# Empty expert places skipped, first mixer weights split in the projection with keys loaded by SyncE, hidden rows split between the down chunks

## What was changed

Projection: the tiles of the mixer's first weights and of the token rows are now allocated ahead of the projection and shared with it, so that the first block of the mixer's weights is loaded and split there. All four chunks of w_v are split one after the other, and TensorE waits for them one by one. Mixer: SyncE loads the first query and keys, the first scores come behind eight products, the waits for the stored values move from the projection's end to GpSimd in the mixer, and the store of spare rows is gone. Routing and experts: an empty place gets index 1536, past the bound, so that gather and scatter leave it out, with the gather tile set to zero once; the hidden rows are split between the two down chunks. Last layer norm: the loads of later rows share semaphores in pairs.

```diff
 # projection
+            sp.wait_ge(v_lo_ok, 3)
+            sp.dma_start(w_raw[:, 0, :], a["w_cxb"][0:1, :, :].rearrange("a p n -> p (a n)")).then_inc(w_in[0], 16)
...
+            pool.wait_ge(x_lo_ok, KD + 2)
+            for c in range(2):
+                pool.dma_start(edge_x[c], a["x_edge"][c:c + 1, :].broadcast_to([P, D])).then_inc(edge_x_in, 16)
...
-            for s in range(6):
-                pool.wait_ge(v_stored[s], 16 * len(range(s, nv, 6)))
...
-            v_high(0)
-            v_high(1)
+            for c in range(4):
+                v_high(c)
             copy_out(2 * i + 1, i, 1, 1.0)
-            v_high(2)
-            v_high(3)
+
+            act.wait_ge(w_in[0], 16 * (nblk // 2) + 16)
+            act.wait_ge(w_used, nblk + 2)
+            act.activation(w_hi[:, 0, :], w_raw[:, 0, :], ACT.Copy).then_inc(w_hi_ok, 1)
...
-            pe.wait_ge(v_lo_ok, 4)
...
+                    if j == 0 and k % 2 == 0:
+                        pe.wait_ge(v_lo_ok, k // 2 + 1)
 # mixer
+LATE_AT = {"scores": (8, 18, 28, 37), "norm": (13, 23, 32, 41), "turn": (17, 27, 36, 45), "values": (20, 30, 39, 48)}
 STEP_AT = {"scores": (1, 12, 23, 34), "norm": (6, 17, 28, 39), "turn": (10, 21, 32, 44), "values": (13, 24, 35, 48)}
...
+            sp.dma_start(q[:, :], qk[0:1, :, 0:TILE].rearrange("a p n -> p (a n)")).then_inc(first_q_in, 16)
+            sp.wait_ge(const_ok, 1)
+            rows_0 = KEY_ROWS[0] * GRID
+            sp.dma_start(key[:, 0:rows_0], qk[HP:HP + 1, :, KEY_FIRST[0] * GRID:KEY_FIRST[0] * GRID + rows_0]
+                         .rearrange("a p n -> p (a n)")).then_inc(first_key_in, 16)
+            for at in META_COLS:
+                sp.dma_start(key[:, rows_0 + at:rows_0 + at + NMETA], qk[HP:HP + 1, :, NTOK:NCOL]
+                             .rearrange("a p n -> p (a n)")).then_inc(first_key_in, 16)
...
-            load_query(0, 0)
-            pool.wait_ge(const_ok, 3)
-            load_keys(0, 0)
+            load_bias(0, 0, 0)
+            cut_query(16, 1, first_q_in)
+            for s, v in enumerate(v_stored):
+                pool.wait_ge(v, 16 * len(range(s, NTOK // P + 1, 6)))
...
-            act.dma_start(acc_rows[NTOK:NTOK + P, :], a["x_rows"][0:P, :]).then_inc(h_stored, 16)
-            act.wait_ge(h_stored, NSUB * 32 + 17)
+            act.wait_ge(h_stored, NSUB * 32 + 1)
 # routing
+            link(pool.memset(ahead["xg"][:, :, :], 0.0))
...
-            link(dve.tensor_scalar(code[:, :], second[:, :], 0.0, None, ALU.max))
+
+            link(dve.scalar_tensor_tensor(code[:, :], empty[:, :], NTOK + 1.0, second[:, :], ALU.mult, ALU.add))
             link(dve.tensor_copy(r["table"][:, :], code[:, :]))
-            link(dve.scalar_tensor_tensor(code[:, :], empty[:, :], spare[:, 0:1], second[:, :], ALU.mult, ALU.add))
-            link(dve.tensor_copy(r["dest"][:, :], code[:, :]))
 # experts, gather and scatter
-                                        in_offset=bass.IndirectOffsetOnAxis(ap=index[:, s:s + 1], axis=0))\
+                                        in_offset=bass.IndirectOffsetOnAxis(ap=index[:, s:s + 1], axis=0),
+                                        bounds_check=NTOK - 1, oob_is_err=False)\
...
-                                        out_offset=bass.IndirectOffsetOnAxis(ap=out_index[:, s:s + 1], axis=0))\
+                                        out_offset=bass.IndirectOffsetOnAxis(ap=out_index[:, s:s + 1], axis=0),
+                                        bounds_check=NTOK - 1, oob_is_err=False)\
 # experts, ScalarE (VectorE the same with low and hidden_low)
-                    for c, slot in chunks(1):
-                        high(b, v, 1, c, slot)
-                act.wait_ge(ht_ok, b + 2)
-                act.activation(h_hi[:, :], h_ps[:, :], ACT.Copy).then_inc(h_hi_ok, 1)
+                    high(b, v, 1, *chunks(1)[0])
+                    hidden_high()
+                    high(b, v, 1, *chunks(1)[1])
+                with act.Else():
+                    hidden_high()
```

More of the change, by code:

```diff
@@ L106, in score_bias, with project_qkv @@
     return b.reshape(NT * HP * NCB, P, 2, KEY_MAX * KCOLS)
-def project_qkv(nc, a, x_hi, x_lo, ident, qk, v_rows, edges, stored, v_stored):
+def project_qkv(nc, a, x_hi, x_lo, w_raw, w_hi, w_lo, rows, ident, qk, v_rows, edges, stored, v_stored):
     x_cols, w_qk = a["x_cols"], a["w_qk"]
@@ L124, in project_qkv @@
         x_raw = sb("qkv_x_raw", [P, 2, NCOL])
[L125 to L128, removed]
+        res = rows[:, :, :].rearrange("p s n -> p (s n)")[:, 0:2 * NCOL].rearrange("p (s n) -> p s n", s=2)
         bank = [[ctx.enter_context(nc.psum_tensor(f"qkv_ps{s}{t}", [P, 512], F32)) for t in range(4)]
                 for s in range(2)]
-        edge_x = sb("qkv_edge_x", [P, 2, D])
+        edge_x = [x_raw[:, 1, 0:D], sb("qkv_edge_x", [P, D])[:, :]]
         edge_w = sb("qkv_edge_w", [P, 2, 2, D])
@@ L186, in _ @@
             load_w(sp, 1, 0, 1)
-            for c in range(2):
-                sp.dma_start(edge_x[:, c, :], a["x_edge"][c:c + 1, :].broadcast_to([P, D])).then_inc(edge_x_in, 16)
             with sp.Fori(1, nblk // 2) as i:
@@ L288, in edge_feature @@
             def edge_feature(f, i, s):
+                dve.wait_ge(edge_x_in, 32)
                 dve.wait_ge(edge_w_in[s], i * 16 + 16)
@@ L293, in edge_feature @@
                     dve.wait_ge(edge_cx_ok, f * 4 + j + 1)
-                    dve.tensor_tensor_reduce(out=edge_prod[:, :], in0=edge_w[:, s, j // 2, :], in1=edge_x[:, j % 2, :],
+                    dve.tensor_tensor_reduce(out=edge_prod[:, :], in0=edge_w[:, s, j // 2, :], in1=edge_x[j % 2],
                                              scale=1.0, scalar=0.0, op0=ALU.mult, op1=ALU.add,
@@ L323, in _ @@
             dve.memset(edges[:, :], 0.0).then_inc(edge_ok, 1)
-            dve.wait_ge(edge_x_in, 32)
             with dve.Fori(0, nq // 2) as i:
@@ L344, in _ @@
             copy_out(2 * i, i, 0, 1.0)
-            v_low(0)
-            v_low(1)
+            for c in range(4):
+                v_low(c)
             edge_feature(2 * i, i, 0)
             copy_out(2 * i + 1, i, 1, 1.0)
-            v_low(2)
-            v_low(3)
+            dve.wait_ge(w_hi_ok, nblk + 5)
+            dve.tensor_tensor(w_lo[:, 0, :], w_raw[:, 0, :], w_hi[:, 0, :].bitcast(F32), ALU.subtract)\
+               .then_inc(w_lo_ok, 1)
             edge_feature(2 * i + 1, i, 1)
@@ L409, with attention_schedule @@
 TURN_AT, LOGITS_AT = 9, 12
-def attention_schedule(first):
-    steps = FIRST_AT if first else STEP_AT
+def attention_schedule(first, late=False):
+    steps = LATE_AT if late else FIRST_AT if first else STEP_AT
     for chunk in range(6 * KD + 1):
@@ L448, with mixer @@
 LOG_BANK = [5, 5, 5, 2]
-def mixer(nc, a, x_hi, x_lo, qk, v_rows, edges, ident, logits, h_rows, acc_rows):
+def mixer(nc, a, x_hi, x_lo, w_raw, w_hi, w_lo, rows, v_stored, qk, v_rows, edges, ident, logits, h_rows, acc_rows):
     with ExitStack() as ctx:
@@ L459, in mixer @@
         y_hi, y_lo = sb("y_hi", [P, FB * TILE], F32R), sb("y_lo", [P, FB * TILE], F32R)
-        w_raw = sb("w_raw", [P, 2, D])
-        w_hi, w_lo = sb("w_hi", [P, 2, D], F32R), sb("w_lo", [P, 2, D], F32R)
         conv_wb = sb("conv_wb_sb", [P, 4 * FB])
@@ L470, in mixer @@
         bias = sb("bias", [P, NCB, 2, KEY_MAX * KCOLS])
-        rows = sb("rows", [P, SUB_T, D])
         stats = sb("stats", [P, 12])
@@ L514, in mixer @@
         key_in = sem("key_in")
+        first_q_in, first_key_in = sem("first_q_in"), sem("first_key_in")
         val_in = [sem(f"val_in{j}") for j in range(NCB)]
@@ L562, in _ @@
         def _(sp):
+            sp.sem_inc(w_in[0], 16)
+            sp.dma_start(q[:, :], qk[0:1, :, 0:TILE].rearrange("a p n -> p (a n)")).then_inc(first_q_in, 16)
[6 more added lines that the diff above has]
+                             .rearrange("a p n -> p (a n)")).then_inc(first_key_in, 16)
             def load(n, half, src, width=D):
@@ L576, in _ @@
             for t in range(NT):
-                with sp.Fori(0, HP) as p:
+                if t == 0:
+                    for j in range(1, NPAIR):
+                        load(j, j, a["w_cxb"][j:j + 1, :, :])
+                with sp.Fori(1 if t == 0 else 0, HP) as p:
                     for j in range(NPAIR):
@@ L606, in _ @@
                 pool.sem_inc(s, 1)
-            pool.memset(neg_half[:, :], -0.5).then_inc(const_ok, 1)
             def load_query(t, p):
@@ L624, in load_keys, with cut_query @@
                                    .rearrange("a p n -> p (a n)")).then_inc(key_in, 16)
-                landed, scored = pool.to_reg(g * 16 + 16), pool.to_reg(g * 2 * NCB + 1)
+                cut_query(pool.to_reg(g * 16), pool.to_reg(g * 2 * NCB + 1), q_in)
+            def cut_query(landed, scored, q_in):
                 pool.wait_ge(const_ok, 3)
@@ L662, in load_pair @@
                 load_values(t, p, NCB - 1)
-            load_query(0, 0)
-            pool.wait_ge(const_ok, 3)
-            load_keys(0, 0)
```

(85 more changed lines are left out.)

## The program it belongs to

```python
proj = x @ w_in                       # q | k | v | B | C | x_conv | gate_att | gate_conv
att  = neighbourhood_attention(q, k, v, rpb) @ w_att_proj     # 8 x 16 window on a 64-wide grid
conv = (B * conv3(C * x_conv)) @ w_conv_proj
h = LN1(ALPHA * x + (sigmoid(gate_att) * att + sigmoid(gate_conv) * conv) @ w_out)
# 32 experts: the best of 4 groups, then the best two of its 8 experts, in blocks of 128 rows
padded = (counts + MOE_BLOCK - 1) // MOE_BLOCK * MOE_BLOCK
xb = x_pad[buf_tok].reshape(n_blocks, MOE_BLOCK, D_MODEL)
def block_fn(xblk, e):
    h = jax.nn.silu(xblk @ w_e_gate[e]) * (xblk @ w_e_up[e])
    return h @ w_e_down[e]
y = jax.ops.segment_sum(yb * buf_gate[:, None], buf_tok, num_segments=n + 1)[:n]
out = LN2(ALPHA * h + y)
```

## Where the time went without the edit

| | |
|---|---|
| median of 3 runs | 2224.86 us (2221.87 to 2225.1) |
| profiled execution, its own time | 2223.48 us |
| span of the profiled execution | 2221.6 us |
| mean granted TensorE clock | 0.963 |
| TensorE busy | 2060.8 us, 93% of the span |
| VectorE busy | 1309.1 us, 59% |
| ScalarE busy | 951.2 us, 43% |
| GpSimd busy | 438.5 us, 20% |

### One profiled run, no edit

One profiled execution on the slowest core, in us unless ns is written; L12 is line 12 of the kernel. 1 busy time (PEld: TensorE's weight loads), 2 busy tenths in 40 slices (PEclk: granted clock), 3 DMA queues, 4 the chain that ended last, 5 costly groups with the idle time before them and its releaser, 6 DMA issues. The chain is left out here.

```text
span 2221.6 us, 34590 instructions
## 1 busy us (share of the span) xinstructions
PE 2060.8 (93%) x10014; PEld 1660.6 (75%) x10015; DVE 1309.1 (59%) x1854; ACT 951.2 (43%) x1161; POOL 438.5 (20%) x539
## 2 busy tenths in 40 slices
PE   7999699999999999999999999759999999999980
PEld 6988477788877778887777888647887888888860
DVE  4440266633466663346666334478986759999845
ACT  3111133344323334432333343017775647777644
POOL 0000433300023330001231000111222322223324
PEclk9999799999999999999999999859999999999995
DMA  7331544522433442244333223258999879999966
GB/s 252 143 119 48 162 135 138 169 90 99 155 145 132 143 159 94 97 147 152 116 125 115 99 94 123 86 211 327 393 348 353 318 265 393 392 393 393 355 204 236
DMA packets 103193, 439.80 MB, mean 198 GB/s; under 512 B 20096, under 2 KB 21632, under 8 KB 77520
## 3 DMA queue, kind: packets, MB, share of 16 engines
q1 hardware_dynamic: 65536, 335.64, 39.5%
q0 software_dynamic: 33536, 89.12, 13.8%
q10 hardware_dynamic: 4064, 14.32, 1.7%
HBM read 391.54 MB, written 47.81 MB: 198 GB/s over the span
## 5 line engine op out<-in xcount | busy, mean ns | idle before, releaser
L1655 DVE TENSOR_TENSOR e_lo<-e_raw,e_hi 128x2048 fp32r<-128x2048 f32 x192 | 431.8, 2287 | 88.0 <-ACT e_hi L1604 81.3
L859 DVE TENSOR_TENSOR w_lo<-w_raw,w_hi 128x1024 fp32r<-128x1024 f32 (+1 forms) x167 | 195.4, 1170 | 363.7 <-ACT w_hi L705 363.4
L1604 ACT ACTIVATE e_hi<-e_raw 128x2048 fp32r<-128x2048 f32 x192 | 360.0, 1915 | 108.7 <-issue 75.8
L1081 PE MATMUL bank<-x_hi,w_hi 128*128 128x512 f32 x960 | 390.8, 407 | 11.2 <-DVE w_lo L859 11.2
L1083 PE MATMUL bank<-x_hi,w_lo 128*128 128x512 f32 x960 | 375.9, 392 | 0.0
L1082 PE MATMUL bank<-x_lo,w_hi 128*128 128x512 f32 x960 | 375.5, 391 | 0.0
L1081 PEld LDWEIGHTS bank<-x_hi,w_hi 128*128 128x128 f32 x960 | 180.8, 188 | 79.4 <-issue 44.9
L1722 PE MATMUL e_ps<-e_hi,e_x_hi 128*128 128x512 f32 x576 | 232.4, 403 | 4.6 <-DVE e_x_lo L1662 4.6
L1723 PE MATMUL e_ps<-e_lo,e_x_hi 128*128 128x512 f32 x576 | 228.7, 397 | 0.0
L1724 PE MATMUL e_ps<-e_hi,e_x_lo 128*128 128x512 f32 x576 | 228.5, 397 | 0.0
L1083 PEld LDWEIGHTS bank<-x_hi,w_lo 128*128 128x128 f32 x960 | 180.7, 188 | 39.2
(11 more groups left out here) (271 smaller groups left out, 3512.4 us busy)
## 6 DMA issues: line engine op xcount, KB each, us to landing
e_raw<-in_w_e_gate SPq DMA_DIRECT2D x64, 1024.0 KB, 9.3
e_raw<-in_w_e_up SPq DMA_DIRECT2D x64, 1024.0 KB, 9.9
e_raw<-in_w_e_down SPq DMA_DIRECT2D x64, 1024.0 KB, 11.5
w_raw<-in_w_cxb SPq DMA_DIRECT2D x72, 512.0 KB, 4.0
w_raw<-in_w_gates SPq DMA_DIRECT2D x72, 512.0 KB, 3.2
qkv_edge_w<-in_w_edge SPq DMA_DIRECT2D x8, 1024.0 KB, 6.6
val<-v_rows POOLq DMA_DIRECT2D x112, 64.0 KB, 2.6
bias<-in_score_bias POOLq DMA_DIRECT2D x16, 416.0 KB, 4.2
```

The costliest lines, as they stand in the source:

```text
L859: dve.tensor_tensor(w_lo[:, half % 2, 0:width], w_raw[:, half % 2, 0:width], w_hi[:, half % 2, 0:width].bitcast(F32), ALU.subtract).then_i ...
L1081: pe.matmul(ps, w_hi[:, half % 2, w], hi, start=start, stop=False)
L1604: act.activation(hi[:, slot, :], raw[:, slot, :], ACT.Copy).then_inc(hi_ok[part], 1)
L1655: dve.tensor_tensor(lo[:, slot, :], raw[:, slot, :], hi[:, slot, :].bitcast(F32), ALU.subtract)\
```

## A guess before measuring

TensorE was taken to bound most of the kernel, leaving its waits at seams and two transfers' ends to win: 13 + 3 + 4 + 3 + 3 + 3 = 29 us off 2224.9, so 2196 us, range 2184 to 2211.

## Timing with the edit

New time over old: 0.994, so faster.

The changed kernel takes 2209.93 us (median of 4 runs, 2209.22 to 2211.48) beside 2223.95 us of the kernel before on the same chip: 14.0 us faster, a ratio of 0.994 with a 95% interval of 0.9927 to 0.9952. The forecast was 2196 us, 29 us faster. The time lies in the forecast range, but the gain is less than half of the forecast one. The profiled span went from 2221.6 to 2207.7 us, 13.9 us.

The account below looks back on a forecast made before the run.

Parts of the forecast that it names:

- the seam: Projection to mixer: TensorE's waits of 11.2 and 7.7 us go but for about 6 us, 13 us, plus 3 at low clock.
- The clock: Seam from projection to mixer, running at clock 0.81: a shorter time at low clock gives 3 us, an estimate.
- The wait for the split of w_v: Projection: TensorE's wait of 4.4 us for this split goes, giving 4 us.
- The store of spare rows: Mixer's end: this store, started after the last logits, goes; its landing, by its group's shortest 3.5 us, gives 3 us.
- The low part of the hidden rows: TensorE's 6.9 us wait for it shrinks by one 2.3 us VectorE down chunk and some of ScalarE's: 3 us.
- First gather and last scatter: Both ends of the expert blocks, on the path: with about a third of places empty, 3 us for both.
- The stretch of the experts: Expert blocks, 1500 to 2120 us: TensorE busy 614.41 of 620 us, so fewer gathered or scattered places gain nothing.
- The rival: Expert blocks: bounds check lengthens gathers and scatters, rows reach TensorE late, 1 us per block, about 2232 us; slower 0.03.

## Looking back

### Why the prediction was right in its direction and wrong in its size

**Main cause of the measured outcome.** The kernel got 14.0 us faster (2223.95 to 2209.93 us) because TensorE no longer waits for the splits around the mixer's start: the mixer's first product starts 13.8 us earlier (246.23 to 232.45 us), 7.0 us of it within the projection and 6.8 us at the seam to the mixer. This is read from the two traces; no run undid these two parts of the change alone. What else the change gained and lost nearly cancels: 2.3 us are given back in the first tile, 4.0 us won up to the first gather, 4.7 us lost up to the last gate (a gate is ScalarE's silu, one in each expert block) and 3.1 us won behind it. The gain is half of the forecast because the mixer's first loads, now issued together, held each other up: with only the layer norm's 1 MB of rows issued after the first head pair, the changed kernel took 2204.47 us, 5.5 us less.

**The failed step: the seam, forecast 16 us, measured 4.5.** The prediction let TensorE's waits for the first weights and for keys, 18.9 us together, shrink to about 6 us, for the meeting of the engines and the second weights, and put nothing for the keys; it added 3 us for a shorter time at low clock. The waits came to 4.4 + 5.5 + 2.6 = 12.5 us, the 5.5 us being keys, and by the first tile's first store only 11.5 of the 13.8 us were left, where 7.0 were the projection's. The change asks for the keys 15 us earlier, at 233.3 instead of 248.4 us, and there they took longer to land: 4.6 to 6.0 us before and 6.2 to 11.0 us after. At 232 to 236 us the two loads of the layer norm's rows, conv and router constants, the first bias and two blocks of weights are asked for as well, and from 237 to 257 us the transfers ran at a DMA share of 1.02. With the layer norm's rows out of the way the same key loads landed in 3.4 to 3.7 us, TensorE did not wait for them at all, and the second weights landed in 6.9 instead of 12.4 us. The keys went out on SyncE's queue at 233.3 to 234.2 us and the layer norm's rows on ScalarE's at 233.35 to 233.84 us, so their order of issue did not shelter the keys.

The Trainium skill's page "DMA: Bandwidth & Descriptors", section "Queues, rings and completion order", says that each DMA engine takes packets in turn from the queues that have work for it; the landing of the keys with and without the other queue's 1 MB, 11.0 and 3.7 us at most, agrees with that.

The collision was not there to this size before: moving the same 1 MB in the kernel before gave 2221.8 us beside 2223.75 us, an interval of the ratio that just touches 1, and 2.1 us less wait for keys. From the mixer's first product to the first tile's first store it made about 3 us, where it made 5.8 us in the changed kernel.

The 11.5 us that the seam fell short divide as follows. With the layer norm's rows late the seam gained 10.3 us (a lead of 7.7 us at the projection's end, of 18.0 us at the first tile's first store), so 5.8 us are the collision with these rows. The waits left there, 4.4 us for the meeting and 3.3 us for the second weights, are 1.8 us above the 6 us that the forecast allowed. The wait for the second weights stayed at 3.25 us when GpSimd's values and later biases were held back too (2206.31 us); what sets it is not settled. The other 3.9 us are the 3 us for the clock and a rest of about 1 us that was not traced.

**The clock.** The forecast of 3 us came from a granted clock of 0.81 in the 60 us around the seam, which rose to 0.89. These stretches ran at the lower level, 0.50, that is 1.2 GHz: before (one line) and after (two lines).

```profile
237.20:261.10 23.90, 7.22 (x17) 0.50 0.77 235
```

```profile
232.80:236.20 3.40, 3.40 (x10) 0.50 0.72 178
...
243.00:253.30 10.30, 5.50 (x13) 0.50 1.05 241
```

Before, the low stretch lay mostly over TensorE's waits, and TensorE worked in 7.2 of its 23.9 us. After, it worked in 8.9 of 13.7 us, so no less of its work ran at the lower level than before, and nothing came back. A low mean clock over a stretch with long waits says little of what the work in it would gain.

**The wait for the split of w_v, forecast 4 us, measured 7.0.** The wait went as forecast, 4.4 us, and with it the low clock behind it, which the prediction left out: from 150 to 165 us the clock was 0.79 before and is 1.00 after, and 0.21 of 15 us is 3.2 us at most.

**The store of spare rows, forecast 3 us, measured 3.6.** Right: from the last logits to ScalarE's first instruction of the routing it is 4.05 us before and 0.48 us after.

**The low part of the hidden rows, forecast 3 us: right for the last block, but the blocks ahead of it got longer.** TensorE's wait in the last block went from 6.9 to 4.7 us, and from the last gate to the end the time fell from 84.2 to 81.1 us. With the hidden rows behind both down chunks again it is 83.7 us; the five kernels with the split take 81.1 to 81.9 us there. But over the 21 blocks from the third to the 24th gate, kernels with the split take 383.6 to 385.0 us and those without it 382.1 to 382.7 us. The prediction took the block as fixed by TensorE and let a new order on ScalarE and VectorE cost nothing. In the whole time the two cannot be told apart: with the split undone the kernel took 2211.69 us (2206.81 to 2212.08) beside 2209.93 us.

**First gather and last scatter, forecast 3 us, measured 0 to 1.** The first gather's wait fell from 9.3 to 8.4 us. From the start of the last scatter to the first load behind it it is 14.4 us before and after (2167.0 to 2181.4, 2153.0 to 2167.4). With empty places gathered and scattered again the kernel took 2209.16 us, the same time. The prediction took a third off a median landing of 10.4 us, by the rows that were left; but that median is of all transfers of the accumulator rows, stores and loads too, the last scatter landed in 6.0 us before and in 5.9 us after, and a skipped place keeps its packet. That the 36 blocks themselves gain nothing from fewer bytes was foreseen and held: TensorE is busy 618.59 of 620 us there.

**The stretch of the experts, forecast 0, lost 4.4 us from first to last gate.** Some 1.9 us are in the first block, 18.8 to 20.7 us from gate to gate, and they go with the granted clock, as the stretches between these two gates show, before and after:

```profile
1499.71:1518.53 18.82, 14.37 (x61) 0.91 0.68 250
```

```profile
1484.53:1505.21 20.68, 15.77 (x62) 0.83 0.66 243
```

TensorE waits 4.2 us in this block in every trace, and the clock falls there. The four traces with a clock of 0.91 in the block take 18.8 to 19.0 us, the four with 0.83 take 19.8 to 20.7 us. Two of the six kernels with the new mixer start are among the first four, so this loss did not come in every one of them. Of the rest, 1.1 us lie between the third and the 24th gate, where kernels with the split of the hidden rows are longer, and 1.4 us in the last twelve blocks. There the split does not explain it: with it undone these blocks took 220.5 us, beside 219.4 us with it and 218.1 us before. TensorE's waits there for the low part of gathered rows are 0.2 us in the three kernels that read row 0 for an empty place and 0.6 to 1.9 us in the five that skip it; whether the skipping causes them is open.

**The rival, not seen.** The rival was that bounded gathers and scatters take longer and rows reach TensorE late, at 1 us per block. Nothing of this size happened: TensorE's only wait for a gather is still the first, and with the skipping undone the time is the same.

### What to carry to other kernels

When a load is moved to an earlier moment, its landing time has to be taken anew from what else is issued at that moment: list all loads of that stretch with their bytes and the time they are first used, and issue those that are first used later behind the ones that something waits for. Count a wait as removed only if everything that TensorE needs next is ready too; here the second weights, behind the keys in the same queue, became the next wait. Take a landing time from the very transfer that stands on the path: the last scatter landed in 6.0 us, where the median of its group was 10.4 us. A change that helps only the last of many equal blocks should be priced in every block it runs in.

### What the runs showed of the hardware

Places beyond the bound of an indirect transfer save their bytes and not their packets: from the first gather to the last scatter 235.49 MB became 221.35 MB with 37,878 packets in both, and the packets under 512 B rose by 3,456 (4,208 to 7,664). That is the number of empty places: 39 gathers and 36 scatters of 128 places are 9,600, less 3,072 places in use in each direction. The packets of the queue of gathers and scatters took 14.2% of the DMA engines' time instead of 21.4%.

A small load that something waits for was slowed by a large one that another engine's queue issued in the same microsecond: 368 KB of keys landed in 6.2 to 11.0 us beside 1 MB of the layer norm's rows and in 3.4 to 3.7 us without them.

TensorE's pace in a block that it fills almost wholly moved with the order of the work on ScalarE and VectorE: with the split of the hidden rows the 21 blocks from the third to the 24th gate took 0.04 to 0.14 us more per block of 18.1 us than without it. TensorE's waits in them do not account for it: they come to 0.8 to 1.1 us in the three traces without the split and 0.7 to 1.5 us in the five with it. In the last twelve blocks the same comparison did not hold.
